# Differential attention: q and k rotated ahead of their norm scaling, two outputs in another PSUM bank, one modulation product moved

## The diff under test

- `rotate` is split in `rotate_sin` (the four products with the sine table into `qk_b`) and `rotate_cos` (the product with the cosine table in place, and the sum). Both now run before `scale_rows`, which is the last step and raises `roped`. The scale is one number for each group of 64 columns, and the rotation mixes columns of one group only.
- In a head, `rotate_sin` stands behind the difference of t = 3, and `rotate_cos` and `scale_rows` ahead of the difference of t = 4. The convolution tap of t = 3 moves behind the split of the next weights in t = 4.
- `OUT`, where the five outputs of a head are accumulated: t = 0 and 1 move from bank 7 (which also holds scores) to bank 3, t = 3 from bank 3 to bank 7. The wait of `values` for the next block's first exponential stays for t = 2 alone. The order of the copies in `out_unit` follows.
- The product a1 moves from behind the next head's first scores to behind tc.

```diff
-EVEN = (("", "q1", "q2"), ("", "q3", "q4"), ("", "v0", "a0"), ("", "b0", "v1"), ("tq tk tc", "a1", "Q0 b1"))
-ODD = (("", "q1", "q2"), ("", "q3", "q4"), ("", "v2", "a0"), ("", "v3", "b0 v4"), ("tq tk tc", "a1", "Q0 b1"))
+EVEN = (("", "q1", "q2"), ("", "q3", "q4"), ("", "v0", "a0"), ("", "b0", "v1"), ("tq tk tc a1", "", "Q0 b1"))
+ODD = (("", "q1", "q2"), ("", "q3", "q4"), ("", "v2", "a0"), ("", "v3", "b0 v4"), ("tq tk tc a1", "", "Q0 b1"))
...
-OUT = (7 * 512 + P, 7 * 512 + 2 * P, 7 * 512 + 3 * P, 3 * 512 + 2 * P, 3 * 512 + P)
+OUT = (3 * 512 + 2 * P, 3 * 512 + 3 * P, 7 * 512 + P, 7 * 512 + 2 * P, 3 * 512 + P)
...
-            for t in (4, 3, 0, 1, 2):
+            for t in (4, 0, 1, 3, 2):
                 at = 52 + TT * (h % 2) + t
                 ins = nc.scalar.mul(o_tok[:, t, h * P:(h + 1) * P], flat[:, OUT[t]:OUT[t] + P], st[:, at:at + 1])
-                if t in (3, 2):
+                if t in (1, 2):
                     ins.then_inc(s["o_out"], 1)
...
                     dve.wait_ge(s["qkrs"], seen("qkrs"))
-                    link(nc.vector.tensor_tensor(heads3, heads3, st[:, 8:28].unsqueeze(2).to_broadcast([P, 20, HD]), ALU.mult))
-
-                def rotate():
+                    nc.vector.tensor_tensor(heads3, heads3, st[:, 8:28].unsqueeze(2).to_broadcast([P, 20, HD]), ALU.mult).then_inc(s["roped"], 1)
+
+                def rotate_sin():
...
                     link(ins)
+
+                def rotate_cos():
+
                     a4 = qk_a[:].rearrange("p (c m n) -> p c m n", m=2, n=HD)
                     c4 = rope_c[:].rearrange("p (c n) -> p c n", n=HD).unsqueeze(2).to_broadcast([P, 10, 2, HD])
                     link(nc.vector.tensor_tensor(a4, a4, c4, ALU.mult))
-                    nc.vector.tensor_tensor(qk_a[:], qk_a[:], qk_b[:], ALU.add).then_inc(s["roped"], 1)
+                    link(nc.vector.tensor_tensor(qk_a[:], qk_a[:], qk_b[:], ALU.add))
...
                 sums_of_squares()
+                rotate_sin()
+                rotate_cos()
                 scale_rows()
-                rotate()
                 split_low(QSLOT, 0)
                 conv(4)
                 largest(0)
                 for h in range(HEADS):
                     for t in range(TT):
-                        if t == 4 and h < HEADS - 1:
-                            rotate()
-                        elif t < 4:
-                            conv(1 if h < HEADS - 1 else 2)
-                        difference(h, t)
-                        if h == HEADS - 1 and t < 4:
-                            conv(1)
+                        last = h == HEADS - 1
+                        if t == 3 and not last:
+                            difference(h, t)
+                            rotate_sin()
+                        elif t == 4 and not last:
+                            rotate_cos()
+                            scale_rows()
+                            difference(h, t)
+                            split_low(QSLOT, 0)
+                            conv(1)
+                        else:
+                            if t < 4:
+                                conv(2 if last else 1)
+                            difference(h, t)
+                            if last and t < 4:
+                                conv(1)
                         if t == 1 and h % 2 == 0 and h < HEADS - 2:
                             split_low(VSLOT, 0)
-                        if t == 3 and h < HEADS - 1:
-                            scale_rows()
-                        if t == 4 and h < HEADS - 1:
-                            split_low(QSLOT, 0)
                         if (h, t) != (HEADS - 1, TT - 1):
                             largest((t + 1) % TT)
-                        if t == 2 and h < HEADS - 1:
+                        if t == 2 and not last:
                             sums_of_squares()
...
                     pe.wait_ge(s["aT_out"], seen("aT_out"))
-                    if t < 3:
+                    if t == 2:
                         pe.wait_ge(s["expd"], seen("expd", 0) + 2 * (TT * h + t + 1) + 1)
```

## The computation

```python
def trunk_layer(x, cvec, lp, lam_init, ctx_kv):
    mod = jnp.einsum('bd,de->be', jax.nn.silu(cvec), lp['w_ada']) + lp['b_ada']
    ...
    q = rms_norm(q.reshape(B, L, A_HEADS, 2, A_QK_DIM), lp['q_norm_g'])
    k = rms_norm(k.reshape(B, L, A_HEADS, 2, A_QK_DIM), lp['k_norm_g'])
    ...
        q = axial_rope(q)
        k_all = jnp.concatenate([ctx_kv[0], axial_rope(k)], axis=1)
    ...
    o = diff_attention(q, k_all, v_all, lam)
# in diff_attention, per block of 128 queries
    s = jnp.einsum('bqhmd,bkhmd->bmhqk', qblk, k) * scale
    p = jax.nn.softmax(s, axis=-1)
    a = p[:, 0] - lam * p[:, 1]
    o = jnp.einsum('bhqk,bkhe->bqhe', a, v)
# rms_norm(x, g) = x * rsqrt(mean(x * x) + EPS) * g; axial_rope multiplies by cos and sin of the position
```

## Baseline

| what | value |
|---|---|
| median of 3 runs | 2956.15 us (2953.84 to 2965.1) |
| profiled execution, its own time | 2957.45 us |
| span of its profile | 2954.9 us |
| TensorE busy | 2761.2 us (93%) |
| VectorE busy | 1949.0 us (66%) |
| ScalarE busy | 1551.0 us (52%) |
| GpSimd busy | 378.8 us (13%) |
| granted TensorE clock, mean | 0.972 |

### Profiler output for the unedited kernel

How to read it: one execution, slowest core, us unless ns; L and a number is a source line. 1 busy time by engine, 2 the same in 40 slices (tenths; PEclk the granted TensorE clock), 3 DMA queues, 4 the chain that set the end, 5 groups by cost and what they waited for, 6 DMA issues and landing times.

```text
span 2954.9 us, 42115 instructions
## 1 busy us (share of the span) xinstructions
PE 2761.2 (93%) x17280; PEld 2236.5 (76%) x17280; DVE 1949.0 (66%) x2011; ACT 1551.0 (52%) x1995; POOL 378.8 (13%) x239
## 2 busy tenths in 40 slices
PE   6999997999988999999989999989999599999998
PEld 5988886999975666666689788779999466666665
DVE  2266666873447888888743666577534588888886
ACT  5245455224237777777552455543232477777774
POOL 0411010000011211111122011100000211111110
PEclk9999998999998999999999999989999799999999
DMA  7223322222268999999932232222222599999995
GB/s 262 78 83 99 94 94 66 79 86 93 101 219 310 373 375 375 372 375 376 327 125 72 79 108 90 78 87 72 72 100 100 178 343 370 376 375 373 373 375 215
DMA packets 373999, 605.63 MB, mean 205 GB/s; under 512 B 13040, under 2 KB 164720, under 8 KB 373040
## 3 DMA queue, kind: packets, MB, share of 16 engines
q1 hardware_dynamic: 360496, 551.67, 53.0%
q0 software_dynamic: 13312, 51.28, 5.7%
HBM read 572.62 MB, written 30.28 MB: 204 GB/s over the span
## 4 chain that ended last, share of the span: by engine, by line
PE 66%; DMA 13%; DVE 10%; issue 3%; ACT 3%; POOL 3%; SPq 1%; DVEq 0%; ACTq 0%; POOLq 0%
PE ps L1366 19%; PE ps L1368 19%; PE ps L1367 19%; DMA m_raw<-in_w 11%; PE ps L1562 3%; DVE m_lo L1286 3%; POOL stats L482 2%; DVE stats L1068 1%; PE ps L1595 1%; POOL m L516 1%; DVE qk_b L1056 1%; PE ps L1584 1%; SPq L332 1%; DVE qk_a L1047 1%; DVE qk_a L1061 1%
## 5 line engine op out<-in xcount | busy, mean ns | idle before, releaser
L843 ACT CAST m_hi<-m_raw 128x2048 fp32r<-128x2048 f32 x384 | 733.0, 1912 | 298.9 <-DMA m_raw<-in_w 282.9
L1286 DVE TENSOR_TENSOR m_lo<-m_raw,m_hi 128x2048 fp32r<-128x2048 f32 x384 | 861.7, 2285 | 24.9 <-PE ps L1368 11.7
L1366 PE MATMUL ps<-h_hi,w_hi 128*128 128x384 f32 (+2 forms) x1408 | 440.2, 313 | 16.7 <-DVE h_lo L992 9.4
L1367 PE MATMUL ps<-h_lo,w_hi 128*128 128x384 f32 (+2 forms) x1408 | 437.4, 311 | 0.0
L1368 PE MATMUL ps<-h_hi,w_lo 128*128 128x384 f32 (+2 forms) x1408 | 437.0, 310 | 0.0
L1366 PE MATMUL ps<-m_hi,xs_hi 128*80 128x512 f32 x1024 | 406.9, 397 | 3.4 <-DVE xs_lo L1303 3.4
L1367 PE MATMUL ps<-m_lo,xs_hi 128*80 128x512 f32 x1024 | 404.5, 395 | 0.0
L1368 PE MATMUL ps<-m_hi,xs_lo 128*80 128x512 f32 x1024 | 404.3, 395 | 0.0
L1366 PEld LDWEIGHTS ps<-h_hi,w_hi 128*128 128x128 f32 x1408 | 268.1, 190 | 21.9 <-issue 21.9
L1366 PE MATMUL ps<-w_hi,h_hi 128*128 128x256 f32 x960 | 280.2, 292 | 3.1 <-ACT pool_branch L679 1.8
L1368 PE MATMUL ps<-w_hi,h_lo 128*128 128x256 f32 x960 | 271.4, 283 | 0.0
(11 more groups left out here) (292 smaller groups left out, 4730.7 us busy)
## 6 DMA issues: line engine op xcount, KB each, us to landing
m_raw<-in_w SPq DMA_DIRECT2D x384, 1024.0 KB, 10.3
raw<-in_w_in SPq DMA_DIRECT2D x72, 512.0 KB, 5.3
raw<-in_w_ada SPq DMA_DIRECT2D x64, 512.0 KB, 5.0
raw<-in_w_gate SPq DMA_DIRECT2D x48, 512.0 KB, 4.6
ada_in_a<-in_w_ada SPq DMA_DIRECT2D x10, 1024.0 KB, 12.1
raw<-in_w_proj_a SPq DMA_DIRECT2D x16, 512.0 KB, 4.2
raw<-in_w_out SPq DMA_DIRECT2D x16, 512.0 KB, 6.0
x_kept<-x POOLq DMA_DIRECT2D x2, 2560.0 KB, 10.5
```

What stands on the lines that cost most here:

```text
L843: nc.scalar.copy(m_hi[:, g % HIS], m_raw[:, g % RAWS]).then_inc(s["m_high"], 1)
L1286: nc.vector.tensor_tensor(m_lo[:, g % LOS], m_raw[:, g % RAWS], m_hi[:, g % HIS].bitcast(F32), ALU.subtract).then_inc(s["msplit"], 1)
L1366: pe.matmul(out, wh, xh, start=first, stop=False, skip_group_check=True)
L1367: pe.matmul(out, wh, xl, start=False, stop=False, skip_group_check=True)
```

## A guess before measuring

TensorE was taken to bound the attention stage. Rotation 22 us, moved product 6 and moved outputs about 3 made 31; with 7 from the clock, 38 us, giving 2918 us, range 2899 to 2938.

## On the chip

Faster: a run takes 1.0% less time than it did.

| what | before | after |
|---|---|---|
| median, same chip | 2960.62 us | 2927.38 us (2923.85 to 2933.12, 4 runs) |
| ratio after / before | | 0.9897 (95% interval 0.9879 to 0.9915) |
| span of the profile | 2954.9 us | 2922.0 us |
| attention, first layer | 340.8 us | 325.8 us |
| attention, second layer | 341.0 us | 326.9 us |

"Attention" is counted from the start of GpSimd's first power in the layer to the start of the last value product. Of the 32.9 us by which the span shrank, 15.0 and 14.1 lie there, 29.0 together (sums and differences are taken before rounding). The other 3.8 lie outside, where the change does nothing: in six further profiles of kernels with the same code outside attention that part took between 2269.0 and 2276.4 us, with no relation to what was changed, so the 3.8 us are left aside. The ratio of 0.9897 is 30 us of 2960.

What follows compares the result with a forecast made beforehand.

Steps and rivals of the forecast that it cites:

- The main cause: Attention, 175 to 475 us: TensorE waits mostly for the turning of rotated q and k, 13.8 us in 7 waits.
- How early q and k are rotated: VectorE at a head crossing: rotating while GpSimd works gives rotated q and k at about 295.7 instead of 298.7, 2.95 us earlier.
- the power would be done by then: GpSimd at the crossing: the power ends at 292.0 us, before VectorE's cos product and sum are done and scaling starts.
- What TensorE can take of it: TensorE's waits for rotated q and k: long gap gives 2.95 of 5.9, other six nearly all; 10.9 us per layer, 22 in both.
- The clock: Stretches after gaps, such as 300 to 335 us at 0.90: two losses of about 3.5 us go, 7 us.
- The moved modulation product: Product fills TensorE's wait for copied q and k: some 3 of 3.3 us per layer, 6 in both.
- The two moved outputs: Value products in attention: two outputs that need no exponential any more give about 3 us.
- The sum: Whole kernel: 31 us from waits and 7 from the clock, 38 us, giving 2918 us.
- The way that the prediction named for a slower kernel: Product (1.93 us) and tap (0.89 us) delay each of 14 next heads, 39 us, clock stays low: 2965 us; slower 0.03.

## Looking back

### Why the prediction was right, and which of its terms were not

**The main cause.** In the kernel before, TensorE stood still at each step from one head to the next until VectorE had rotated q and k: 13.8 us per layer in 7 waits (one of 5.9, three of 2.46 and three of 0.18 us). The chain in front of it ran one after the other: GpSimd's power of -0.5 (4.15 us), then VectorE's scaling, maxima and rotation. The change lets VectorE rotate while GpSimd works, and scale at the end. The wait fell to 3.2 us per layer, 21 us less in both. The proof is in two kernels. With the old order put back and all else changed, the time was 0.9999 of the kernel before (0.9986 to 1.0013). With the new order alone, and the convolution tap moved with it, it was 0.9888 (0.9871 to 0.9904), against 0.9897 (0.9879 to 0.9915) for the whole change, and attention in both layers shrank by 27.9 us, against 29.0.

**How early q and k are rotated: right.** The prediction laid VectorE's steps end to end and had them rotated 2.95 us earlier after the sums of squares. The chain shortened from 10.93 to 7.95 us, by 2.98, and the 2.01 us for which VectorE had waited for the power at each step are gone. Not all of it is the order: with only the convolution tap put back between the sums and the difference the chain took 8.81 us, so the order gave 2.12 and the tap's new place 0.86. The prediction left the tap out of the chain without naming it as a gain. It had also said that the power would be done by then. It ends at 290.34 and is wanted at 293.16. Computing the power a second time in each head added 13.5 us to attention over 14 steps, where a power still in the chain would have added some 50.

**What TensorE can take of it: right.** The saving was cut to the gap where TensorE had little idle time, and to the shift in the one long gap of 5.9 us. It put this at 10.9 us per layer; measured, 13.8 less 3.2 is 10.6. The long gap kept 3.2 us, where the prediction had left 2.95. All of TensorE's idle time in attention fell by 20.8 us in both layers, for the 22 of this term.

**The clock: right in kind and about in size.** The prediction had 7 us from stretches at half clock (1.2 for 2.4 GHz) that would go with the gaps, two of 3.5 us. In the stretch from 300 to 335 us the granted clock was 0.90 before and 1.00 after, and the small modulation product behind the gap took 1.93 us before and 1.07 after. Over the attention of a layer TensorE's 2489 or 2490 instructions kept it busy for 309.3 and 309.5 us before and for 304.5 and 306.1 after, 8.2 us less in both layers, while the granted clock rose from 0.96 to 0.98. With the new order alone it was 5.8 us less. The Trainium skill says in "TensorE: Matmul & The Clock Gate", section "What's actually happening", that the low clock is the default state and activity releases it. This trace agrees as far as the 1.93 us stand behind a gap of 2.46 us that the change closed. But a gap of the same 2.46 us, at 213 to 215 us, had no fall of the clock behind it (1.00 from 200 to 235 us), so not every such gap costs this.

**The moved modulation product: wrong.** The prediction gave the product that was moved ahead of the next head's first scores 3 us per layer, 6 in all, as it would fill TensorE's wait for the copied q and k. It filled it: 3.3 us per layer fell to none. But it had stood in another gap. Behind the next head's first scores, TensorE has the small products and the projection of the head after that, and then needs the copies of the previous head's five outputs, which ScalarE makes only after two exponentials. Without the product there, that wait grew from 0.6 to 5.3 us per layer, 3.2 of it at the last step, where no projection stands in between. The critical chain of the changed kernel shows it:

```profile
298.44 1.30 PE ps L1571 x8
...
299.84 0.83 DVE stats L1071
...
300.70 0.76 ACT probs L552
...
301.48 0.88 ACT probs L552 x2
302.36 1.30 ACT o_tok L571 x5
303.66 0.04 issue
303.70 1.35 PE ps L1571 x8
```

Scores, maxima, two exponentials, five copies, and then the scores of the next block: TensorE's own work in between ended 0.35 us earlier. With the product alone put back, the time was 0.9897 of before, as for the whole change. Attention took 2.4 us longer in both layers together, but TensorE's idle time in it was 3.7 us shorter. What outweighed that was busy time at a lower granted clock, nearly all of it in the first layer (310.4 against 304.5 us), and no run shows that the product's place caused it. So the 6 us did not come; by idle time the move lost 3.7 us. The step that failed was to count the wait it would fill and not the work that it had been in its old place.

**The two moved outputs: too large.** The prediction gave them about 3 us. The wait of the value products for exponentials did fall, from 5.9 to 3.3 us per layer, more than it had allowed for; but with the outputs alone put back, attention took only 1.9 us longer in both layers together, and the time did not move (0.9895). Part of the wait only moved on in TensorE's order. In the changed kernel the scores waited 3.2 us per layer for exponentials where they waited 2.7 with the outputs put back, the value products 2.5 for 1.8 us for the turned probabilities, and the turning 1.9 for 1.1 us for the difference.

**The sum.** Predicted were 38 us and 2918 us; the medians differ by 33.2 us, the ratio of 0.9897 stands for 30 us, and the time is 2927.4, within the range of 2899 to 2938. In attention 29.0 us went: idle time and clock, 22 and 7 by prediction and 20.8 and 8.2 measured, are that sum. Of the 9 us of the product and the outputs 1.1 came, by the difference to the new order alone. The way that the prediction named for a slower kernel, the product and the tap delaying each next head by 39 us in all, did not happen: TensorE's order had room for them. The tap's new place, which the prediction counted as a risk, was of some use. With it alone put back ahead of the difference of the fourth block (t = 3), attention was 4.2 us longer in both layers together (2.2 us of it idle time of TensorE), and the wait for the rotated q and k 4.8 instead of 3.2 us.

### What to carry to other kernels

When a slow step on one engine only makes a factor, and the work behind it is linear in that factor, apply the factor last and do the rest beside the slow step; the gain in idle time is the shorter of the hidden time and the idle time of the engine that bounds the stage. The clock can add to it: here 21 us of waits went, and 28 us of time with the new order alone. Before filler work is moved into a gap, look at which wait it stands in front of now: what it hides there comes back. A wait in the profile can be worth less than its length, as the next instruction may wait for the same producer: 2.2 us more of one wait cost 0.7 to 1.2 us here.

### What the hardware showed besides

GpSimd's power on 128x20 elements did not take the same time everywhere. It took 4.14 us in the kernel before, and 3.56 us in the changed one, where the convolution tap no longer runs at its start (the first power of each layer aside, which is told below). With the tap alone put back it took 4.14 again. When it was computed twice, the first took 3.56 and the second 4.57, the latter starting 0.31 us into VectorE's cosine product. These rows fit a simple reading. The power started at 287.86 while a tap ran to 288.58, 0.72 us more, and took 0.58 longer; it started at 292.11 while the cosine product ran to 293.28, 1.17 us more, and took 1.01 longer. Four more powers fit. The first of each layer started with nothing of VectorE beside it in the kernel before and took 3.57 us; in the changed kernel a sine product ran for 0.31 us more, and it took 3.74. In the kernel with the power twice, leftovers of 0.78 us of the rotation's sum and of 1.37 us of a cosine product went with powers of 4.17 and 4.76 us. In all that had a leftover the excess over 3.56 is 0.13 to 0.17 us less than the leftover. So GpSimd seems to be held for as long as the large VectorE instruction in flight at its start still runs. The rows of the cosine product and of the tap (kernel with the power twice, kernel before):

```profile
291.80 1.48 DVE L1065 TENSOR_TENSOR qk_a<-qk_a,rope_c 128x1280 f32<-128x1280 f32 x1
```

```profile
287.68 0.90 DVE L1033 SCALAR_TENSOR_TENSOR zc<-zc,small 128x655 f32<-128x655 f32 x1
```

The Trainium skill says in "GPSIMD Engine Reference", section "1. Specifications", that GpSimd shares its SBUF interfaces with VectorE, with contention when a VectorE instruction has two SBUF inputs. The tap and the cosine product are such instructions, and the trace agrees so far. But the four sine products, also with two inputs, ran for 1.68 us in the middle of a power that took 3.56 us, so not every overlap costs. Why the start matters was not tried and stays open.
